# Two chunks of each feed-forward interleaved, and the first norm's squares summed from x transposed

### Which function is being tuned?

```python
x += 1/2 * SwiGLU_1(RMSNorm(x))        # D = 1024, D_FF = 2816
h = RMSNorm(x); q, k, v, C, B, u, g_attn, g_conv = split(h @ W_in)
a = SlidingWindowGQA(q, k, v)          # window 128, bias = rel_bias[bucket(position distance)]
c = B * conv3_causal(C * u)
x += (sigmoid(g_attn) * a + sigmoid(g_conv) * c) @ W_out
x += CrossAttn(RMSNorm(x), RMSNorm(mem))
x += 1/2 * SwiGLU_2(RMSNorm(x))
out = RMSNorm(x)

def swiglu_ffn(h, w_gu, w_down):
    gate, up = jnp.split(h @ w_gu, 2, axis=-1)
    return (jax.nn.silu(gate) * up) @ w_down
```

### What was edited?

The weights of chunks 0 and 1 of each feed-forward come alternately, a block of one and a block of the other, so that each pair of parts of the normed input serves two blocks before the next is needed; the transposed input's later parts are fetched before blocks 4 and 6. The sum of squares of the first norm is made from x transposed: GpSimd squares its eight parts and adds them up, TensorE multiplies the sum by a column of ones. Token-major x is fetched behind block 13 and not block 7, and ScalarE's square pass over it falls away. The distances are worked out after the activation of chunk 0.

```diff
     def ffn(n):
-        for c in range(CHUNKS):
+        yield ("gu", n), 8
+        for c in range(2, CHUNKS):
             yield ("gu", n, c), 4
-            if c >= 2:
-                yield ("down", n, c - 2), 2
+            yield ("down", n, c - 2), 2
...
             for n in range(1, HALVED):
-                fetch_xT(n + 1)
+                if n == 2:
+                    fetch_xT(2)
                 sp.dma_start(raw[:, n, :], weights[n, :, :]
                              ).then_inc(first_in[n], 16)
             for k, n in list(enumerate(RING))[HALVED:]:
+                if n in (4, 6):
+                    fetch_xT(n // 2 + 1)
                 fetch(k)
-                if n == RAW - 1:
+                if n == X_BEHIND:
                     sp.dma_start(xs[:, :, :], x).then_inc(x_in, 16)
...
+            for kt in range(DT):
+                if kt in XT_PARTS:
+                    pool.wait_ge(xT_in[XT_PARTS.index(kt)], 16)
+                if kt == 0:
+                    pool.tensor_tensor(esum[:, :], early[:, 0, :], early[:, 0, :], ALU.mult).then_inc(early_squared, 1)
+                else:
+                    if kt >= 3:
+                        pool.wait_ge(early_summed, kt - 2)
+                    pool.tensor_tensor(esq[:, kt % 2, :], early[:, kt, :], early[:, kt, :], ALU.mult
+                                       ).then_inc(early_squared, 1)
+                    pool.wait_ge(early_squared, kt + 1)
+                    if kt >= 2:
+                        pool.wait_ge(early_summed, kt - 1)
+                    pool.tensor_tensor(esum[:, :], esum[:, :], esq[:, kt % 2, :], ALU.add).then_inc(early_summed, 1)
...
+            def first_chunks(f, after_two_blocks):
+
+                tiles = tiles_of(f)
                 for b in range(4):
-                    rows(("gu", f, c), (b,), [gu_bank(f, c, i) for i in range(len(tiles))],
-                         [tok(t) for t in tiles], hT, norm=3 * f if c == 0 else None)
+                    for c in range(2):
+                        rows(("gu", f, c), (b,), [gu_bank(f, c, i) for i in range(len(tiles))],
+                             [tok(t) for t in tiles], hT, norm=3 * f if c == 0 else None)
                     if b == 0:
-                        after_first_block()
+                        after_two_blocks()
+                    if b == 2 and f == 0:
+                        early_sums()
+
+            def early_sums():
+
+                pe.wait_ge(early_summed, DT - 1)
+                for t in range(2):
+                    ins = pe.matmul(bank[7][:, t:t + 1], esum[:, tok(t)], ones[:, 0:1], start=True, stop=True)
+                ins.then_inc(early_added, 1)
...
-            keep(RAW)
-            e.wait_ge(x_in, 16)
-            square_root((0, 1), 0, xs, 0)
...
+            e.wait_ge(early_added, 1)
+            e.wait_ge(eps_made, 1)
+            e.activation(rstd[:, 0, 0:2], bank[7][:, 0:2], ACT.Sqrt, bias=epst[:, 0:1], scale=1.0 / D).then_inc(rooted, 1)
...
                 for c in range(CHUNKS):
-                    after(END[("gu", f, c)])
                     if c == 0:
+                        keep(END[("gu", f, 0)] + 2)
+                        e.wait_ge(block_done, END[("gu", f, 0)])
                         e.wait_ge(rstd_made, 1 if f == 0 else 5)
+                    else:
+                        after(END[("gu", f, c)])
...
+                    if f == 0 and c == 0:
+                        distances()
...
-            look_at_positions()
             e.wait_ge(made_consts, 3)
-            e.wait_ge(x_in, 16)
             ffn(0)
```

More of the change, by code:

```diff
@@ L83 @@
     END[_step] = BLOCKS
+for _n in range(2):
+    for _c in range(2):
+        FIRST[("gu", _n, _c)] = FIRST[("gu", _n)] + _c
+        END[("gu", _n, _c)] = FIRST[("gu", _n)] + 7 + _c
 HALVED = 4
+X_BEHIND = 13
 XT_PARTS = (0, 1, 2, 4, 6, DT)
@@ L110, with block_at @@
 AHEAD_PAIRS = [FIRST[("down", 1, c)] // 2 for c in (1, 4, 7)] + [
-    FIRST[("gu", 1, 0)] // 2 + 1, FIRST[("gu", 1, 1)] // 2 + 1] + [FIRST[("down", 1, c)] // 2 for c in (0, 2, 3)]
+    FIRST[("gu", 1)] // 2 + n for n in (1, 3)] + [FIRST[("down", 1, c)] // 2 for c in (0, 2, 3)]
 AHEAD_AT = [FIRST[("mv", 0)] + n for n in (10, 14, 16)]
 RING = [n for n in range(BLOCKS) if n // 2 not in AHEAD_PAIRS]
+def block_at(step, b):
+    return FIRST[step] + (2 * b if step[0] == "gu" and step[2] < 2 else b)
 def slot_end(i):
@@ L155, in build @@
         hT = sb("hT", [P, 2, DT, 2 * P], F32R)
-        memhT, gfin, result, ahead_memory = overlay([("memhT", [P, 2, DT, M], F32R)],
+        memhT, esum, esq, gfin, result, ahead_memory = overlay([("memhT", [P, 2, DT, M], F32R)],
+                                                    [("esum", [P, 2 * P], F32), ("esq", [P, 2, 2 * P], F32)],
                                                     [("gfin", [P, D], F32), ("result", [P, D], F32),
@@ L216, in build @@
         rooted, rstd_made = sem("rooted"), sem("rstd_made")
-        squared = sem("squared")
+        squared, early_squared, early_summed, early_added = (
+            sem(n) for n in ("squared", "early_squared", "early_summed", "early_added"))
         qscale_made = sem("qscale_made")
@@ L376, in _ @@
                                base=0, pattern=[[-1, P]], channel_multiplier=1).then_inc(made_consts, 1)
-            pool.wait_ge(high_made, 2)
-            pool.dma_start(ipos[:, :], places).then_inc(pos_in, 16)
+            for kt in range(DT):
[12 more added lines that the diff above has]
+                    pool.tensor_tensor(esum[:, :], esum[:, :], esq[:, kt % 2, :], ALU.add).then_inc(early_summed, 1)
+                if kt == 3:
+                    pool.dma_start(ipos[:, :], places).then_inc(pos_in, 16)
             pool.wait_ge(const_in, 16)
@@ L458, in rows @@
                 for b in blocks:
-                    n = FIRST[step] + b
+                    n = block_at(step, b)
                     if n >= HALVED:
@@ L488, in conv_columns, with gate_up @@
                 ins.then_inc(block_done, 1)
-            def gate_up(f, c, after_first_block):
+            def gate_up(f, c):
                 tiles = tiles_of(f)
@@ L495, in gate_up @@
                     pe.wait_ge(act_made, per_tile(f, c - 2, 0))
+                rows(("gu", f, c), range(4), [gu_bank(f, c, i) for i in range(len(tiles))],
+                     [tok(t) for t in tiles], hT)
+            def first_chunks(f, after_two_blocks):
+                tiles = tiles_of(f)
                 for b in range(4):
-                    rows(("gu", f, c), (b,), [gu_bank(f, c, i) for i in range(len(tiles))],
-                         [tok(t) for t in tiles], hT, norm=3 * f if c == 0 else None)
+                    for c in range(2):
+                        rows(("gu", f, c), (b,), [gu_bank(f, c, i) for i in range(len(tiles))],
+                             [tok(t) for t in tiles], hT, norm=3 * f if c == 0 else None)
                     if b == 0:
-                        after_first_block()
+                        after_two_blocks()
[6 more added lines that the diff above has]
+                ins.then_inc(early_added, 1)
             def turn_act(f, c):
@@ L574, in memory_keys, with ffn @@
                 columns(FIRST[("mk", j)], bank[MK_BANK[j]][:, 0:M], memhT, slice(0, M))
[L576 to L582, removed]
+            def ffn(f, after_two_blocks=lambda: None):
+                first_chunks(f, after_two_blocks)
+                if f == 0:
+                    pe.wait_ge(made_consts, 3)
+                turn_act(f, 0)
+                for c in range(2, CHUNKS):
+                    gate_up(f, c)
+                    turn_act(f, c - 1)
                     with_bias = f == 0 and 3 <= c < 3 + BIAS_ROUNDS
@@ L863, in _, with high_half @@
             e.wait_ge(const_in, 16)
[L864 to L872, removed]
-                e.activation(wsp[:, n, 0, hs(k)], raw[:, n, hs(k)], ACT.Copy).then_inc((half_high, high_made)[k], 1)
-            emitted = HALVED
-            keep(RAW)
-            e.wait_ge(x_in, 16)
-            square_root((0, 1), 0, xs, 0)
+            def high_half(n, k):
+                e.activation(wsp[:, n, 0, hs(k)], raw[:, n, hs(k)], ACT.Copy).then_inc((half_high, high_made)[k], 1)
+            for b in range(4):
+                for k in range(2):
+                    kt = 2 * b + k
+                    if kt in XT_PARTS:
+                        e.wait_ge(xT_in[XT_PARTS.index(kt)], 16)
+                    high(0, kt, early[:, kt, :])
+                    if b == 0:
+                        e.wait_ge(half_in[k], 16)
+                        high_half(0, k)
+                    elif 2 * b < HALVED:
+                        if k == 0:
+                            e.wait_ge(first_in[2 * b], 16)
+                        high_half(2 * b, k)
+                if 2 * b < HALVED:
+                    e.wait_ge(first_in[2 * b + 1], 16)
+                    for k in range(2):
+                        high_half(2 * b + 1, k)
+                    emitted = 2 * b + 2
```

(71 more changed lines are left out.)

### What does the profiler show before the change?

One profiled execution on the slowest core, in us unless ns is written; L12 is line 12 of the kernel. 1 busy time (PEld: TensorE's weight loads), 2 busy tenths in 40 slices (PEclk: granted clock), 3 DMA queues, 4 the chain that ended last, 5 costly groups with the idle time before them and its releaser, 6 DMA issues.

```text
span 506.5 us, 8366 instructions; the slowest of 8 cores (504.4 to 506.5 us)
## 1 busy us (share of the span) xinstructions
PE 491.4 (97%) x2528; PEld 415.0 (82%) x2528; DVE 383.2 (76%) x494; ACT 331.8 (66%) x471; POOL 40.0 (8%) x72
## 2 busy tenths in 40 slices
PE   6889999999999999999999999999999999999995
PEld 5668888888888888888999888889788878888883
DVE  2687747766987877566988986986934879998983
ACT  3676444346455444487887888767855789888883
POOL 0103200110110000101122001200000100000000
PEclk9899999999999999999999999999999999999998
DMA  7999998448556746628976689699899999987951
GB/s 167 325 314 268 307 286 257 119 171 265 162 164 216 232 133 218 207 83 270 302 248 235 200 292 279 213 337 332 256 322 344 332 319 327 308 286 252 332 202 43
DMA packets 35163, 125.67 MB, mean 248 GB/s; under 512 B 4208, under 2 KB 4592, under 8 KB 34736
## 3 DMA queue, kind: packets, MB, share of 16 engines
q1 hardware_dynamic: 31920, 114.57, 69.2%
q0 software_dynamic: 2912, 10.23, 7.9%
q10 hardware_dynamic: 288, 0.34, 0.2%
HBM read 124.53 MB, written 0.59 MB: 247 GB/s over the span
## 4 chain that ended last, share of the span: by engine, by line
PE 88%; DVE 3%; DMA 3%; issue 2%; SPq 2%; ACT 1%; DVEq 0%; ACTq 0%
PE bank L446 25%; PE bank L448 25%; PE bank L447 25%; PE bank L486 4%; DMA raw<-in_weights 3%; PE bank L487 2%; PE bank L512 1%; DVE wsp L1106 1%; PE bank L669 1%; PE bank L549 1%; SPq L344 1%; PE bank L567 1%; PE bank L773 1%; PE bank L655 1%; PE bank L754 1%
## 5 line engine op out<-in xcount | busy, mean ns | idle before, releaser
L827 ACT ACTIVATE wsp<-raw 128x1024 fp32r<-128x1024 f32 x204 | 212.8, 1059 | 97.7 <-PE bank L448 85.3
L1106 DVE TENSOR_TENSOR wsp<-raw,wsp 128x1024 fp32r<-128x1024 f32 x204 | 241.4, 1228 | 17.8 <-ACT wsp L827 16.8
L446 PE MATMUL bank<-wsp,hT 128*128 128x512 f32 x376 | 149.7, 398 | 6.1 <-DVE wsp L1157 4.6
L448 PE MATMUL bank<-wsp,hT 128*128 128x512 f32 x376 | 147.4, 392 | 0.0
L447 PE MATMUL bank<-wsp,hT 128*128 128x512 f32 x376 | 147.0, 391 | 0.0
L446 PEld LDWEIGHTS bank<-wsp,hT 128*128 128x128 f32 x376 | 71.0, 189 | 23.4 <-issue 9.4
L448 PEld LDWEIGHTS bank<-wsp,hT 128*128 128x128 f32 x376 | 70.9, 189 | 15.2
L447 PEld LDWEIGHTS bank<-wsp,hT 128*128 128x128 f32 x376 | 71.1, 189 | 13.9
L446 PE MATMUL bank<-wsp,actT 128*128 128x512 f32 x132 | 53.5, 406 | 0.0
L448 PE MATMUL bank<-wsp,actT 128*128 128x512 f32 x132 | 52.1, 395 | 0.0
L447 PE MATMUL bank<-wsp,actT 128*128 128x512 f32 x132 | 52.1, 394 | 0.0
(11 more groups left out here) (188 smaller groups left out, 580.3 us busy)
## 6 DMA issues: line engine op xcount, KB each, us to landing
raw<-in_weights SPq DMA_DIRECT2D x207, 512.0 KB, 7.2
ahead<-in_weights SPq DMA_DIRECT2D x3, 1024.0 KB, 13.4
rep<-rel_dram POOLq DMA_DIRECT2D x32, 64.0 KB, 5.9
xs<-in_x SPq DMA_DIRECT2D x1, 1024.0 KB, 18.5
memtok<-in_mem POOLq DMA_DIRECT2D x1, 1024.0 KB, 11.5
memx<-in_memT POOLq DMA_DIRECT2D x1, 1024.0 KB, 15.9
ahead_bias<-in_weights POOLq DMA_DIRECT2D x1, 1024.0 KB, 12.4
ahead_keys<-in_weights POOLq DMA_DIRECT2D x1, 1024.0 KB, 11.8
```

The costliest lines, as they stand in the source:

```text
L446: pe.matmul(o, lhs[0], rhs[0], start=start, stop=False)
L448: return pe.matmul(o, lhs[1], rhs[0], start=False, stop=stop)
L827: e.activation(wsp[:, n % SPLIT, 0, :], come(n), ACT.Copy).then_inc(high_made, 1)
L1106: e.tensor_tensor(wsp[:, n % SPLIT, 1, :], come(n), wsp[:, n % SPLIT, 0, :].bitcast(F32), ALU.subtract).then_inc(low_made, 1)
```

### How long did it take before?

| what | value |
|---|---|
| time, median of 3 (lowest to highest) | 508.1 us (507.29 to 510.64) |
| the profiled execution: its own time, span of its slowest core | 508.08 us, 506.5 us |
| PE, DVE, ACT, POOL busy | 97%, 76%, 66%, 8% |
| chain that ended last | PE 88%, DVE 3%, DMA 3%, issue 2%, SP's queue 2%, ACT 1% |
| mean DMA over the span | 248 GB/s |
| granted PE clock, 15 to 22 us, and 22 to 60 us | 0.76, 1.00 |
| GB/s, 11 to 15, 15 to 22, 22 to 30 us | 384, 319, 298 |

### Faster or slower?

The kernel now needs 0.99% more time.

The changed kernel took 513.85 us (median of six), the kernel before 508.4 us beside it; the ratio is 1.0099, 95% interval 1.0081 to 1.0118. It is slower by 1%. Ratios leave out executions in which a die ran at a lowered clock throughout, which medians keep; the last experiment met such ones only, so its times are not compared.

The account below looks back on a forecast made before the run. TensorE, 97% busy, was taken to bound the kernel. The sum was 508.1 - 2.5 + 1, and a little for the second feed-forward's residual wait: 506.3 us, range 502.5 to 510.5.

Parts of the forecast that it names:

- The opening: Opening blocks and first activation: most of 1.4 us late waits go, the 3.7 us gap shortens; 2 to 3 us gained.
- GpSimd's sums: First norm: fifteen GpSimd operations, up to 1.45 us each, end about when block 5 is through; at most 1 us wait.
- The second feed-forward: Its 0.7 us residual wait may go, but the first activation has one block, not four, to hide in: zero.
- The way through DRAM: Distances leave VectorE at about 41 us, return near 57; casts last TensorE until about 59: 1 us charged on average.
- The 16 us: Distances' write and read back: 33.5 to 40.4 us, then 6.9 us and the issues, ending some 16 us later.
- The clock: TensorE's clock: a little regained within the 2 to 3 us gain; a drop after the gap only in the 511 us case.
- The strongest way to slower: Read-back 4 us later still, VectorE's casts stop, clock drops after the gap: 511 us; slower by over 1% had chance 0.12.

Follow-up runs that it names:

- the last experiment: The changed kernel with the distances worked out ahead of the first norm's reciprocal, mask and casts between left behind the first activation: 533.35 us beside 529.26 us before, times set aside.

### Why was the prediction wrong?

**Main cause.** The change put the distances between positions behind the first activation. They go to DRAM and come back, and VectorE makes one-hot rows for the bias of them. They left VectorE at 39 to 43 us instead of 31 to 33, and VectorE still asked for them at about 50 us to make the first one-hot rows. The write to DRAM and the read back took from 13 to 20 us on the cores that waited, so VectorE stood for up to 9.9 us in front of its casts; TensorE ran dry on six of eight cores for 1.9 to 6.3 us and then ran at half clock (granted 0.50). With only that first one-hot moved behind the next casts, the changed kernel took 508.7 us beside 509.11 us before (0.998), against 513.85 us beside 508.4 us (1.0099) as it was: the stand costs the whole loss. The way itself was no longer than before in the mean of the cores (16.2 and 16.9 us), and with the distances worked out ahead of the first activation, all else but the mask as in the change, VectorE stood on no core (a run of which only the order of events is read).

**The opening: right as a mean.** The prediction took 2 to 3 us from the opening (up to the first transposes of an activation). The first transposes came 1.95 us earlier in the mean of the cores, between 3.81 us earlier and 0.77 us later. In the slowest core little of it is left: without the stand the ratio is 0.998, with 1.0001 the upper end of its interval. Before, the opening ended between 35.8 and 37.8 us on all cores; seven of them then waited about 0.6 us for the first activation. In the changed kernel it ends between 32.9 and 37.3 us, without the stand between 32.6 and 37.5 us, and the slowest of eight cores is what is timed. The old wait may have hidden this scatter; that was not tested. Nor did that activation hang on x alone: on core 3 of the kernel before the root was ready at 29.9 us, VectorE made its reciprocal at 32.0 us, behind the distances and a cast, and ScalarE stood 1.1 us for it.

**GpSimd's sums: right on seven cores.** The first norm's squares are now summed by GpSimd. The prediction allowed at most 1 us of wait for them, though its sum has no term for it. On the slowest core they ended at 26.4 us, 2.7 us before TensorE took them at 29.1 us. On core 5, where single operations took up to 1.80 us, TensorE waited 1.61 us:

```profile
28.09 0.58 PE L544 MATMUL bank<-ones,esum 128*128 128x1 f32 x4 [1.61 <-POOL esum L406]
```

**The second feed-forward: nearly right.** The prediction set the loss of one wait there against a new one and said zero, while its sum took 0.3 us off. The 0.69 us wait for the residual went; a wait of 1.28 us for the first activation came. The rest of the kernel, from the first transposes of x to the end, took 294.1 to 295.3 us over the cores (293.7 to 294.0 before). The most is on the slowest core, 1.5 us, where TensorE also waited 1.26 us for a cast.

**The way through DRAM: seen, and mis-sized.** The prediction had VectorE standing from about 49 us, the distances back near 57 us (at about 41 us on their way, and some 16 us for write and read) and TensorE fed until about 59 us, called that "close", and charged 1 us on average. The first and the last were right: VectorE came there at 49 to 54 us, TensorE ran dry at about 58.5 us on the slowest core. Three terms failed:

1. The 16 us. They were added up with 6.9 us for the read, the median of its four pieces on one core of the kernel before. VectorE waits for all four, and on that core the last took 9.0 us: the way took 18.0 us there, and 16.0 to 18.1 us over the cores, with 0.4 to 2.9 us to spare before VectorE asked. A start that is 7 to 12 us later can't be hidden in that, nor in the casts for four blocks that are made ahead, which covered a stand of 3.4 us and not one of 5.5. In the changed kernel the way took 9.9 to 19.7 us; the distances were back at 51 us on core 7 and at 61 us on core 0. An average over cores is no price when the slowest is timed: the charge had to be that of the latest of eight.
2. The way back to TensorE. Behind the landing stand the one-hot and a cast: 60.24 us to 63.40 us on core 1, the slowest, 3.2 us that the sum had not.
3. The clock. Its fall was named for the slower side only, but all six cores with the wait show it (0.86 to 0.93 in the mean of 50 to 75 us, against 1.00 on the two without). At 0.50, matmuls of 512 columns start 0.43 us apart and not 0.23, from 63.4 to about 68.5 us. On core 1 the wait of 4.9 us became 7.5 us.

The strongest way to slower that the prediction named was this one: the read-back late, the casts stopped, the clock down behind the gap, 511 us. So the mechanism was seen; its size and its chance (0.12 for slower by over 1%) were not. All six executions of the changed kernel took 511.76 to 514.7 us. On core 1 the granted clock was 0.50 behind the gap and 1.00 in the stretch before it and again from 70 to 72 us, that is 1.2 and 2.4 GHz. The Trainium skill's page "TensorE: Matmul & The Clock Gate", section "What's actually happening", gives these two states; the trace agrees, with 0.50 behind the gap.

**Why one core is early and another late.** The same read of 64 KB pieces (and the DMA engines' busy tenths while they were issued, 45.0 to 47.2 us on core 7 and 47.9 to 50.4 us on core 0) in the changed kernel, core 7 and then core 0:

```profile
DMA  7993790351000000000000000000005567555020
...
rep<-rel_dram POOLq DMA_DIRECT2D x3, 64.0 KB, 3.0
```

```profile
DMA  6759819199399966759979799513059099639995
...
rep<-rel_dram POOLq DMA_DIRECT2D x5, 64.0 KB, 8.7
```

On core 7 the engines lay idle for much of that time and a piece landed after 3.0 us (median of three); on core 0 weights filled them and it took 8.7 us (median of five). The Trainium skill, "DMA: Bandwidth & Descriptors", section "Issuing engines are not separate DMA queues", says that DMAs of all engines run on the same 16 and interleave; these rows agree. What decides by core whether weights are under way at that moment was not tried. It is no property of a core: core 4, the fastest here with 502.1 us, took 512.7 us in the next execution. Putting the load of x back to its old place left five cores waiting and 512.75 us, so it isn't that alone.

### What carries over to other kernels?

When work is moved behind something, follow its result to whoever consumes it, through every DMA, and set the new slack against the last landing, not the median; the slack that was there can be read beforehand, as the time from the last landing to the instruction that asks for it. An engine that waits in program order holds back all that stands behind the wait, here the casts that feed TensorE. For a program timed by its slowest core, sum by core and take the worst: a mean gain of 2 us and a stand that strikes six cores of eight don't add up to their averages. A wait that is taken away may have been hiding scatter; here that is a guess.

### What did the runs show of the hardware that was not expected?

- A 64 KB read from DRAM issued by GpSimd landed in 3.0 us beside idle DMA engines and in 8.7 us beside weight loads (medians of three and five), in one execution of one program.
- After a gap of 4.9 us the granted clock was 0.50 for some 5 us of full work (63.4 to about 68.5 us on core 1): twelve matmuls 0.43 us apart and not 0.23, by estimate 2.4 us, half of the gap again.
- Elementwise operations of GpSimd on 128x256 float32 took from 0.61 to 1.59 us on core 1, the same shape in each.
